# Chunked matrix memory with carried state, its convolutions and gates woven into the first projection, and two merged stages

**Trace summary.** How to read it: one execution, slowest core, us unless ns; L and a number is a source line. 1 busy time by engine, 2 the same in 40 slices (tenths; PEclk the granted TensorE clock), 3 DMA queues, 4 the chain that set the end, 5 groups by cost and what they waited for, 6 DMA issues and landing times. The chain is left out here.

```text
span 3870.2 us, 48977 instructions
## 1 busy us (share of the span) xinstructions
PE 3233.1 (84%) x20030; PEld 2376.7 (61%) x20030; DVE 1597.6 (41%) x2122; ACT 945.3 (24%) x1276; POOL 509.8 (13%) x539
## 2 busy tenths in 40 slices
PE   7997979967899997986899987598888884887774
PEld 6776339955688886774687766365676672322221
DVE  6664664433544444232644435666433312111112
ACT  5231442311211112121433321233322110111110
POOL 2211001100200000000200001634001002111111
PEclk9998789977899998998999998699999975899897
DMA  3322011124322223443322225311045461999996
GB/s 123 131 106 112 22 46 59 53 73 165 118 72 71 70 76 138 154 151 118 130 76 77 81 80 188 97 60 55 17 169 212 163 243 62 424 417 417 405 407 262
DMA packets 144443, 570.87 MB, mean 148 GB/s; under 512 B 21944, under 2 KB 46200, under 8 KB 123136
## 3 DMA queue, kind: packets, MB, share of 16 engines
q1 hardware_dynamic: 100384, 425.47, 29.3%
q0 software_dynamic: 42720, 130.15, 9.0%
q10 hardware_dynamic: 1152, 12.58, 0.8%
HBM read 463.17 MB, written 124.88 MB: 152 GB/s over the span
## 5 line engine op out<-in xcount | busy, mean ns | idle before, releaser
L52 PE MATMUL in_acc<-in_x_hi,in_w_hi 128*128 128x512 f32 x1024 | 411.8, 402 | 42.8 <-DVE in_x_lo L1536 38.9
L53 PE MATMUL in_acc<-in_x_lo,in_w_hi 128*128 128x512 f32 x1024 | 401.8, 392 | 0.0
L54 PE MATMUL in_acc<-in_x_hi,in_w_lo 128*128 128x512 f32 x1024 | 401.8, 392 | 0.0
L52 PE MATMUL up_acc<-up_x_hi,up_w_hi 128*128 128x512 f32 x704 | 276.4, 393 | 15.9 <-DVE up_x_lo L261 14.1
L53 PE MATMUL up_acc<-up_x_lo,up_w_hi 128*128 128x512 f32 x704 | 275.8, 392 | 0.0
L54 PE MATMUL up_acc<-up_x_hi,up_w_lo 128*128 128x512 f32 x704 | 275.8, 392 | 0.0
L52 PEld LDWEIGHTS in_acc<-in_x_hi,in_w_hi 128*128 128x128 f32 x1024 | 194.4, 190 | 93.6 <-issue 47.4
L2706 PE MATMUL ex_ap<-ex_wa,ex_xT 128*64 128x512 f32 x1088 | 242.2, 598 | 0.8 <-ACT ex_xT L2740 0.8
L53 PEld LDWEIGHTS in_acc<-in_x_lo,in_w_hi 128*128 128x128 f32 x1024 | 194.3, 190 | 44.3 <-issue 4.8
L54 PEld LDWEIGHTS in_acc<-in_x_hi,in_w_lo 128*128 128x128 f32 x1024 | 194.0, 189 | 41.2
L2706 PEld LDWEIGHTS ex_ap<-ex_wa,ex_xT 128*64 128x64 f32 x1088 | 78.0, 139 | 159.3 <-issue 158.1
(11 more groups left out here) (539 smaller groups left out, 6145.7 us busy)
## 6 DMA issues: line engine op xcount, KB each, us to landing
ex_wa<-in_w SPq DMA_DIRECT2D x64, 2048.0 KB, 18.3
ex_wb<-in_ew SPq DMA_DIRECT2D x64, 1024.0 KB, 16.1
in_w_raw<-in_w_in SPq DMA_DIRECT2D x64, 512.0 KB, 3.7
...
```

The lines of the kernel that those rows point to most:

```text
L52: pe.matmul(out, w_hi, x_hi, start=first, stop=False)
L53: pe.matmul(out, w_hi, x_lo, start=False, stop=False)
L54: return pe.matmul(out, w_lo, x_hi, start=False, stop=last)
```

**Starting point.**

| | us |
|---|---|
| median of 3 runs | 3876.27 (3863.0 to 3878.07) |
| the profiled execution | 3871.72, of which the span is 3870.2 |
| `mlstm_stage`, first load issue to the next stage's | 357.92 to 571.97 |
| `rwkv_scan_stage` | 571.97 to 819.62 |
| `rwkv_finish_stage` | 819.62 to 900.99 |
| `attention_stage` starts | 2415.45 |
| PE busy, mean granted clock of the span | 3233.1, 0.898 |

**Reference program.**

```python
def mlstm_group(...):                      # 4 heads, keys of 64, values of 128
    qk = silu(causal_dwconv(p_qk, w, b))   # 4 taps
    ig, fg = softcap(i + i_bias), softcap(f + f_bias)     # 15 * tanh(. / 15)
    # with b_t the running sum of log sigmoid(fg) and m_t the running maximum:
    # s[t, u]  = (q_t . k_u) / 8 * exp(b_t - b_u + i_u - m_t)   for u <= t
    # num_t    = sum_u s[t, u] v_u ;  den_t = sum_u s[t, u]
    # h_t      = num_t / max(|den_t|, exp(-m_t))
    return head_rmsnorm(h) * gain * sigmoid(o)
def rwkv7_group(...):
    y = rwkv7_scan(r, decay, k, v, -kk, kk * a)           # carried 64x64 state a head
    y = head_layernorm(y) * lnx_w + lnx_b                 # over the 64 of a head
    return (y + bonus) * g
def mla_attention(...):
    ang = positions * inv_freq ; cos(ang), sin(ang)       # rotary parts of q and of the shared key
```

**Modification.** Four things are done. **The matrix memory** goes through 16 items, 4 heads by 4 chunks of 256 tokens. An item makes the scores of its chunk alone (256 and 128 columns), and a state of 64 x 129 carried from chunk to chunk stands for all earlier keys. Numerators are token-major: the product is the stationary operand and the values, with a column of ones behind them (`v1`, `W` = 129), move, so a denominator comes out as column 129 and the end of a head works on 128x8 numbers; the result is turned back by transposes. **Its convolutions, SiLU, gate rows and output sigmoid** move into `RwkvSide` in `in1`: the tiles of q and k come as turns 22 to 25 of the new `ORDER`, the gate tile as turn 5, and the gate rows go to scratch (`ml_rows`, `ml_dec`). **The RWKV finish** is merged into the scan: each block is centered by one matmul with a mask, squared, summed by another matmul, its root taken on ACT, and DVE (`scaled`) and POOL (`finish`) do the rest one block later; the scratch `s_y` is gone, and the output is stored block by block. **The rotary angles** and the rotated key move into the side of `in2` (turns 30 to 35), through scratch `trig`; the first head's squares move from POOL to ACT.

```diff
+    head = (np.arange(P)[:, None] // 64 == np.arange(P)[None, :] // 64) / 64.0
+    masks = np.concatenate(lv + below + [r < q, r <= q, r > q, r == q, np.eye(P) - head, head], 1).astype(np.float32)
...
+    NH, DK, NC, LC, W = 4, 64, 4, 256, P + 1
...
+    items = [(h, c) for h in range(NH) for c in range(NC)]
...
+            def evict(i):
+                h, c = items[i]
+                act.wait_ge(num_ready, i + 1)
+                if h >= 2:
+                    act.wait_ge(hb_ready, h - 1)
+                nc.scalar.copy(num_sb[:, h % 2, 2 * c:2 * c + 2, :], num[:, i % 2, 0:2 * W].rearrange("p (t w) -> p t w", t=2)).then_inc(num_copied, 1)
+                act.wait_ge(num_copied, i + 1)
+                if c == 0 and h >= 2:
+                    act.wait_ge(sum_ready, h - 1)
+                for t in range(2 * c, 2 * c + 2):
+                    if t or h:
+                        act.wait_ge(ss_done, DT * h + t)
+                    nc.scalar.activation(junk[:, :], num_sb[:, h % 2, t, 0:P], ACT.Square, accum_out=ss[:, h % 2, t:t + 1]).then_inc(ss_done, 1)
...
+                pe.matmul(score[:, i % 2, 0:LC], k_tile(2 * c), q_cols(0, LC), start=True, stop=True, skip_group_check=True)
+                pe.matmul(score[:, i % 2, LC:384], k_tile(2 * c + 1), q_cols(P, LC), start=True, stop=True,
+                          skip_group_check=True).then_inc(score_ready, 1)
...
+                for t in range(2):
+                    o = num[:, i % 2, t * W:(t + 1) * W]
+                    mm = pe.matmul(o, prod[:, i % NR, t * P:(t + 1) * P], v1[:, 2 * c, h, :], start=t == 0, stop=False, skip_group_check=True)
+                    if t:
+                        mm = pe.matmul(o, prod[:, i % NR, LC:384], v1[:, 2 * c + 1, h, :], start=False, stop=c == 0, skip_group_check=True)
+                    if c:
+                        mm = pe.matmul(o, qs[b:b + DK, hp, c * LC + t * P:c * LC + (t + 1) * P], state[b:b + DK, hp, c, :], start=False,
+                                       stop=True, skip_group_check=True)
+                mm.then_inc(num_ready, 1)
...
+                for n in range(2):
+                    s = 2 * c + n
+                    mm = pe.matmul(st_ps[b:b + DK, c * W:(c + 1) * W], kw[:, s, h, :], v1[:, s, h, :], start=n == 0, stop=n == 1,
+                                   skip_group_check=True)
+                mm.then_inc(state_ready, 1)
...
+                    nc.vector.tensor_copy(state[r, h // 2, 1, :], new).then_inc(state_done, 1)
+                else:
+                    dve.wait_ge(state_done, 3 * h + c)
+                    stt(out=state[r, h // 2, c + 1, :], in0=state[r, h // 2, c, :], scalar=dec[r, h // 2, c:c + 1], in1=new,
+                        op0=ALU.mult, op1=ALU.add).then_inc(state_done, 1)
...
+                dve.wait_ge(rms_ready, h + 1)
+                st.link(nc.vector.reciprocal(inv[:, :], rms[:, :]))
+                if h:
+                    dve.wait_ge(y_turned, 2 * h)
+                tt(hb[:, :, :], num_sb[:, h % 2, :, 0:P], inv[:, :].unsqueeze(2).to_broadcast([P, DT, P]), ALU.mult).then_inc(hb_ready, 1)
...
+            sp.wait_ge(ab_ready, 1)
+            for b in range(1, BUFS):
+                load(b)
+            for b in range(BUFS):
+                load_finish(b)
             for b in range(NB):
+                store(b)
                 if b + BUFS < NB:
                     load(b + BUFS)
-                store(b)
-            for u in range(2):
-                sp.wait_ge(stored[u], 16 * NB // 2)
+                    load_finish(b + BUFS)
+            sp.wait_ge(stored[0], 16 * NB)
...
                     pe.wait_ge(u_copied, n)
                     pe.wait_ge(y_copied, n)
+                if b and c == 0:
+                    pe.wait_ge(rms_ready, b)
...
             def s_part(b, c):
                 n = 2 * b + c
+                if b and c == 0:
+                    pe.wait_ge(yn_ready, b)
...
+            def center(b):
+                pe.wait_ge(y_copied, 2 * (b + 1))
+                pe.wait_ge(ds_done, 2 * (b + 1))
+                pe.matmul(ps[:, BANK_S, :], lv[:, MASK_CENTER:MASK_CENTER + P], ybuf[:, b % 2, :, :, :].rearrange("p m c t -> p (m c t)"),
+                          start=True, stop=True).then_inc(center_ready, 1)
+            def variance(b):
+                pe.wait_ge(sq_ready, b + 1)
+                pe.matmul(ps[:, BANK_Y, :], lv[:, MASK_MEAN:MASK_MEAN + P], sq[:, :, :, :].rearrange("p m c t -> p (m c t)"),
+                          start=True, stop=True).then_inc(var_ready, 1)
...
                         misc(b, 4)
+                        if b:
+                            center(b - 1)
                     if l < NL - 1:
                         step_t(b, l + 1, 0)
                     step_x(b, l, 1)
+                if b:
+                    variance(b - 1)
...
+            def squares(b):
+                act.wait_ge(center_ready, b + 1)
+                nc.scalar.activation(sq[:, :, :, :].rearrange("p m c t -> p (m c t)"), ps[:, BANK_S, :], ACT.Square).then_inc(sq_ready, 1)
+            def root(b):
+                act.wait_ge(var_ready, b + 1)
+                if b:
+                    act.wait_ge(inv_ready, b)
+                nc.scalar.activation(rms[:, :, :, :].rearrange("p m c t -> p (m c t)"), ps[:, BANK_Y, :], ACT.Sqrt,
+                                     bias=C[:, CONST["eps_ln"]:CONST["eps_ln"] + 1]).then_inc(rms_ready, 1)
...
                 misc_copy(b, 0)
+                if b >= 2:
+                    root(b - 2)
                 if b:
...
+                dve.wait_ge(rms_ready, b + 1)
+                if b:
+                    dve.wait_ge(yw_ready, b)
+                nc.vector.reciprocal(inv[:, :, :, :], rms[:, :, :, :]).then_inc(inv_ready, 1)
+                dve.wait_ge(inv_ready, b + 1)
+                tt(yn[:, :, :, :].rearrange("p m c t -> p (m c t)"), ps[:, BANK_S, :], inv[:, :, :, :].rearrange("p m c t -> p (m c t)"),
+                   ALU.mult).then_inc(yn_ready, 1)
+                dve.wait_ge(yn_ready, b + 1)
+                if b:
+                    dve.wait_ge(y1_ready, b)
+                tt(joined(yw[:, :, :, :]), joined(yn[:, :, :, :]), lnx, ALU.mult).then_inc(yw_ready, 1)
...
                 first_masks(b, 1)
+                if b >= 2:
+                    scaled(b - 2)
...
+            def finish(b):
+                pool.wait_ge(yw_ready, b + 1)
+                nc.gpsimd.tensor_tensor(joined(y1[:, :, :, :]), joined(yw[:, :, :, :]), shift, ALU.add).then_inc(y1_ready, 1)
+                pool.wait_ge(y1_ready, b + 1)
+                pool.wait_ge(fin_loaded[b % BUFS], 32 * (b // BUFS + 1))
+                nc.gpsimd.tensor_tensor(y2[:, :, :, :], y1[:, :, :, :], bon[:, b % BUFS, :, :, :], ALU.add).then_inc(y2_ready, 1)
+                pool.wait_ge(y2_ready, b + 1)
+                if b:
+                    pool.wait_ge(stored[0], 16 * b)
+                nc.gpsimd.tensor_tensor(yo[:, :, :, :], y2[:, :, :, :], gate[:, b % BUFS, :, :, :], ALU.mult).then_inc(yo_ready, 1)
...
+        if 22 <= self.ORDER[i] < 26:
+            act.wait_ge(self.acc_free, 2 * i + 2)
+            o = self.o_buf[:, self.kept.index(i) % 2, :]
+            nc.scalar.activation(o, o, ACT.Sigmoid).then_inc(self.sig_done, 1)
...
+        dve.wait_ge(self.acc_free, 2 * i + 2)
+        if n == 0:
+            dve.wait_ge(self.act_done, 12)
+        st.link(nc.vector.tensor_scalar(cv0[:, :], pre[:, 3:3 + SEQ], w(3), self.V[:, VEC["qk_conv_b"] + j:VEC["qk_conv_b"] + j + 1],
+                                        ALU.mult, ALU.add))
+        if n:
+            dve.wait_ge(self.silu_done, n)
+        st.link(taps(cv1, cv0, 2))
+        st.link(taps(cv0, cv1, 1))
+        taps(cv1, cv0, 0).then_inc(self.conv_done, 1)
...
+        if i in self.CONV:
+            self.convolve(dve, i)
+        if 23 <= i < 26:
+            self.gate_rows(dve, i - 23)
...
+        if i == 30:
+            self.turns(dve)
+        if i == 33:
+            self.angles(dve)
+        if i == 35:
+            self.rotations(dve)
```

More of the change, by code:

```diff
@@ new lines, in mlstm_stage @@
+        qk, vT, o_sig = sb("qk", [P, 4, SEQ]), sb("vT", [P, 4, SEQ]), sb("o_sig", [P, NH, SEQ])
+        neg_m, e1 = sb("neg_m", [P, NH, SEQ]), sb("e1", [P, 2, SEQ])
+        rows, cols = sb("rows", [NH, 3, SEQ]), sb("cols", [P, 3, DT, NH])
+        dec = sb("dec", [P, 2, NC])
+        qs = sb("qs", [P, 2, SEQ])
+        v1 = sb("v1", [P, DT, NH, W])
+        kw = sb("kw", [P, DT, NH, DK])
+        state = sb("state", [P, 2, NC, W])
+        arg, wgt, prod = (sb(n, [P, NR, 384]) for n in ("arg", "wgt", "prod"))
@@ L871, with _ @@
+        @block.gpsimd
+        def _(pool):
+            for h in range(NH):
+                for f in range(2):
+                    pool.wait_ge(y_ready, 2 * h + f + 1)
+                    pool.dma_start(y_out[h][:, f * HALF:(f + 1) * HALF], y[:, h % 2, f * HALF:(f + 1) * HALF]).then_inc(stored[h % 2], 16)
+            for u in range(2):
```

(37 more changed lines are left out.)

972 lines of the change are left out of this document (485 added, 487 removed).

**Estimate beforehand.** PE was taken to bound the memory's items and the scan, latency the finish. +4.7 - 110 - 32 - 21 = -158 from 3871.7 gave 3713.5, plus 4.6 for the median: 3718; own range 3690 to 3745, 8 in 10 3682 to 3768.

**Effect.** New time over old: 0.9671, so faster.

| | before | after |
|---|---|---|
| median of 4 runs each, on one chip | 3871.36 (3863.0 to 3878.07) | 3743.64 (3741.0 to 3745.98) |
| ratio, with its 95% interval | | 0.9671 (0.9647 to 0.9695) |
| the profiled execution | 3871.7 | 3744.7 |

A forecast was written before the change was run, and what follows sets the result against it.

The forecast's parts named there:

- The memory's part: Matrix memory stage: from 214.05 us to 104, bounds 88 and 122, so -110 us (-126 to -92).
- a head of 20 us and more: Memory's stage: a head taking this long was named as a sign that the forecast is wrong; it took 15.
- the first rival: Memory's items stay latency-bound at 1.2 GHz: a head 21 to 24 us, stage 128 to 140, about 3750; chance 0.2.
- in1: First projection: PE should not wait for the woven work, but its end comes late, +4.7 us (+3 to +15).
- Loads and gate columns: Start of the memory's stage: values' load at 14.3 us, then arguments, table load and first exponential, 18.3 us.
- Head 0: Memory's first head, also turning values and keys: item 9.9 us at 1.2 GHz, 5.7 at 2.4; 28 taken, 20 to 34.
- Heads 1 to 3: Memory's later heads: PE 14.4 us a head at 2.4 ns a column; 15 taken, 45 in all, bounds 36 and 57.
- Scan and finish: Finish stage of 81.4 us goes, merged scan grows from 248 to 297: net -32 us (-45 to +14 as bounds).
- rival 3: Scan loses its clock because PE waits in every block; at 1.2 GHz throughout, 3950 us; chance 0.04.
- rival 2: Merging scan and finish gives nothing, as root, reciprocal chain and POOL's products stand in PE's path: 3764 us; chance 0.12.
- Attention: Attention's start: angles gone, inverses about 23 us after the first load, -21 us (-15 to -22).
- rival 4: Weaving does not hide and PE waits in the first projection by 10 to 15 us: 3730; chance 0.08.

The follow-up runs named there:

- m2: Changed kernel plus spare matmuls of 416 columns ahead of the memory's items, 8 before the gate columns and 6 behind the first scores: 3743.83 us, ratio 0.9683.
- m1: Changed kernel with the memory's gate columns made by 8 matmuls of 12 columns in place of 24 of 4: 3738.02 us, ratio 0.9669.
- m4: Changed kernel plus one spare matmul of 416 columns in each of the memory's 16 items, none ahead: 3716.08 us, ratio 0.9615.
- m5: Changed kernel plus a spare matmul of 416 columns in each of head 0's four items only: 3736.66 us, ratio 0.9652.
- p1: Changed kernel with the merge of scan and finish undone, the separate finish stage back as before: 3770.41 us, ratio 0.9747.
- m3: Changed kernel plus spare matmuls both ahead of the memory's items and one in each item: 3719.7 us, ratio 0.9622.
- v1: Changed kernel with one spare 416-column matmul an item, gate columns by 8 matmuls, and scan's finish work spread into gaps: 3699.41 us, ratio 0.9561.
- v3: As v1, but with the spare 416-column matmul only in the first and third item of a head: 3699.04 us, ratio 0.9556.
- v2: As v1, but with the spare matmuls cut from 416 to 208 columns: 3713.25 us, ratio 0.9593.

**Why the prediction was right, and what it mis-sized.**

The sign and the range came as forecast, and all parts but one, yet not all of the fit is skill. The forecast's own range, 3690 to 3745, holds the time by 1.4 us. The memory's part (-81.0) lies outside its bounds (-126 to -92; its terms add up to 87 to 122 us, not 88 to 122), and a sign that the prediction named for being wrong came, "a head of 20 us and more": what happened there is the first rival's price.

- **in1: right.** PE had no wait in turns 23 to 26, and from its last matmul to the next stage it is 4.6 us longer, as the term of +4.7 says. The part shows only +2.8 because PE's last matmul starts 1.8 ahead of before, at 350.71. That is luck of this execution: with the same `in1` it starts at 352.77 in m2, whose memory stage begins at 362.82.
- **Loads and gate columns: right by another way.** The first value turn came 18.5 us after the stage's first load (379.25 less 360.73), the term was 18.3. I named the values' load; PE's 24 small matmuls ended last, 0.7 behind it (m1: 17.8).
- **Head 0: mis-sized.** 35.7 (379.25 to 414.94, where PE's last numerators of head 0 start) against 28. The item "at 1.2 GHz" was priced at 9.9 and took 10.1 (390.47 to 400.61), so its bound of 34 came close, but by errors that cancel: its five numerators took 3.2 and not 2.1, and the transposes and the waits for ACT and DVE took less. The 0.43 for a matmul of 129 columns was a slip, since 0.73 for half of one of 512 at 0.88 gives 0.65 at 0.50. My choice of 28 assumed a clock between the levels.
- **"Heads 1 to 3 ... I take 15: 45": the step that failed.** They took 69 us (414.94 to 484.0, where PE's last numerators and the transposes of head 2 are done). My 2.4 ns a column came from matmuls at a clock of 0.88, and I carried their clock over to items of other shapes. The new items got 0.50. That this made the difference is shown by m4: at the upper level the same items, with a spare matmul each, bring the stage to 104.9. The count of the step's work holds: with one spare matmul an item a head takes 16.6 (m4's two periods of the product on DVE, 414.56 to 447.79), of which 15.8 / 4 = 3.9 are the spare ones. The other 12.7 are even under the 14.4 that I had counted on PE.
- **The end:** 9.8 against 12.5.
- **Rival 1** had the right condition, the price of a head (23.9; it said 21 to 24) and the stage (133; 128 to 140, though its terms add up to 137 at most). Its reason was wrong: heads 1 to 3 are not bound by latency, since PE is busy nearly throughout and ACT waits for it.
- **Scan and finish: right.** z_part waits 1.43 (1.55 forecast), centre and variance cost PE 1.12 each (0.95), a block is 34.5 to 34.7 against 29.0 (the mean before) + 2.9 + 2.4 = 34.3, and the clock did not fall (rival 3). The merge gives 30 us, not nothing (rival 2). The Trainium skill, SBUF — State Buffer, "SBUF: two separate sides", has DVE wait behind a GpSimd operation where both DVE inputs lie in SBUF; the row of L1226, 1.21 us beside L1307 on POOL, agrees. Over all blocks L1226 has a mean of 784 ns against 754 for L1163 before, and L1257, with two inputs in SBUF, of 851 against the 0.69 that I took the earlier trace rows. Together that is 1.8 us, so little of the 12 us that the rule could have added came.
- **Attention: right.** The inverses came 22.35 us after the first load (23 forecast), the part gave -23.4.
- **in2: right.** From the first load of the stage ahead of it (`nf`) to `uq` it is 496.93 against 497.25, so the angles are hidden there (rival 4 fell).

The errors add up: -1.9 for `in1`, +29.0 for the memory's stage, +2.8 for the scan, -2.4 for the attention, +3.2 for the rest: 30.7 of the 31.3 between the sum's 158.3 and the 127.0 of the profiled executions. Between the medians the miss is only 25.6, since a fourth run of the kernel before took away the 4.6 that the forecast added for the median, and the profiled execution after stands 1.1 above its own: that too is luck.

**What stays open** is why these items do not raise or hold the clock. PE's busy share alone does not tell it, since that is higher here than in the scan: 10 of 10 us at 0.50, against 219.34 of 240 at 1.00. A start at the higher level was not enough either (m2, m5), and with spare matmuls of 208 columns the clock rose later than with 416. It is also not the same in every execution: without any spare matmul, in the profiled ones of m1 and p1, the clock was up at 1.00 in head 0 and fell with head 1, as these windows of m1 show:

```profile
400.00:410.00 10.00, 8.68 (x52) 6.55 (x50) 5.63 (x18) 6.88 (x21) 0.00 (x0) 1.00 0.00 1
410.00:420.00 10.00, 10.00 (x34) 7.24 (x34) 4.74 (x12) 4.43 (x14) 0.00 (x0) 0.51 0.00 0
```

Their stage was 120.5 in place of 133.1. That moves a single execution by some 13 us, and is why the pieces are read from the traces of their own stages rather than between single times.

The traces leave one rival to the shapes. Each time that the clock fell within the items, it fell within 2 us behind a wait of PE: of 1.27 us for the weighted keys in m2 and m3, and of 1.32 for the state, in the second item of head 1, in m1, p1 and m5. Where it held to the end of the items, PE waited 0.68 at most (m4, v1, v3) or 0.83 (v2). In v3 the spare matmul of head 1's first item makes PE later at the same place, and the wait is shorter:

```profile
410.15 0.46 PE L695 MATMUL ml_num<-ml_v,ml_prod 128*128 128x129 f32 x2 [0.62 <-DVE ml_state L805]
```

The items without a spare matmul keep 1.00 there. So the spare matmuls may hold the clock by covering that wait rather than by their width. Neither is shown: no run takes the wait away without adding work to PE, and in the scan PE waits 1.43 in a block and stays at 1.00. Items of other shapes, a state that DVE makes earlier, and weight loads in another order were not tried.
